# The convolution's h and C products of six channel sets, regrouped from 2 + 4x512 to 5x410 columns

### Which function is being tuned?

```python
proj = jnp.einsum('bsd,de->bse', x, w_in)          # h_c, b_c, c_c, g_conv are column blocks of it
...
def causal_short_conv(u, w):
    s = u.shape[1]
    up = jnp.pad(u, ((0, 0), (CONV_K - 1, 0), (0, 0)))
    y = w[0] * up[:, 0:s]
    for j in range(1, CONV_K):
        y = y + w[j] * up[:, j:j + s]
    return y
...
conv = causal_short_conv(c_c * h_c, conv_w)
y_conv = jnp.einsum('bse,ed->bsd', (b_c * conv) * jax.nn.silu(g_conv), w_conv_out)
```

### What was edited?

The columns of `xP` and `xO` become one tile `xC` of 2080 columns per slice: the halo tokens lie in its columns 30 and 31, the own tokens from column 32 on. For sets 2 to 7 the 2050 columns are made in five pieces of 410, each an h job and a C job of 8 matmuls; sets 0 and 1 are made as before. The dependencies of the convolution's taps name the pieces that they read. All tiles behind `xC` move up by 480 bytes per partition.

```diff
-        xO = at("xO", take(32768), [128, 8, TOK], BF16)
-        xP = at("xP", take(32), [128, 8, 2], BF16)
+        o_x = take(8 * (TOK + 32) * 2)
+        xC = at("xC", o_x, [128, 8, TOK + 32], BF16)
+        xO, xP = xC[:, :, 32:TOK + 32], xC[:, :, 30:32]
...
         def hc_jobs(cc):
             u, ch, ci = ("hc", cc), chS[cc % NCH], cc % NCH
+            fifths = cc >= 2
+
+            def piece(i):
+                c0, n = 410 * i, 410
+                w = [("xO", w) for w in range(4) if c0 - 2 < 512 * w + 512 and c0 + n - 2 > 512 * w]
+                return xC[:, :, 30 + c0:30 + c0 + n], c0, n, w + ([] if i else ["xP"])
+
+            def h_fifth(i):
+                src, c0, n, nm = piece(i)
+                b = cmm(u, 0, src, slice(0, n), nm)
+                S.add("act", lambda e: e.activation(out=hS[i % 2][:, 0:n], in_=ps[b][:, 0:n], func=AF.Copy), writes=[("hS", i % 2)], banks=[b])
+
+            def c_fifth(i):
+                src, c0, n, nm = piece(i)
+                b = cmm(u, 128, src, slice(0, n), nm)
+                S.add("dve", lambda e: e.tensor_tensor(out=ch[:, c0:c0 + n], in0=ps[b][:, 0:n], in1=hS[i % 2][:, 0:n], op=ALU.mult),
+                      reads=[("hS", i % 2)], writes=[("chS", ci, HD[i])], banks=[b])
+
+            if fifths:
+                return [job(6.4, f, i) for i in range(5) for f in (h_fifth, c_fifth)]
...
-                cr, ac = [("chS", ci, d0), ("chS", ci, HD[w])], [("acc", i)]
+                cr, ac = [("chS", ci, HD[j]) for j in range(5) if 410 * j < d0 + 512 and 410 * j + 410 > d0 - 2], [("acc", i)]
+                if cc < 2:
+                    cr = [("chS", ci, d0), ("chS", ci, HD[w])]
                 S.add("act", lambda e: e.activation(out=acc[i][:, :], in_=ch[:, d0:d0 + 512], func=AF.Copy, scale=w2),
-                      reads=cr[0:1] + ["cst"], writes=ac)
+                      reads=cr + ["cst"], writes=ac)
```

More of the change, by code:

```diff
@@ L272, in build @@
         ys = [at(f"ys{i}", o_xh + 4096 * i, [128, DM], F32) for i in range(3)]
-        o_x = o_xh - 32 - 32768
         ys.append(at("ys3", o_x, [128, DM], F32))
@@ L687, in build @@
         run(v_jobs(0, 2, vpairs(2)[8:16]))
-        S.add("dve", lambda e: e.tensor_copy(out=xP[:, :, :], in_=xH[:, :, TOK - 2:TOK]), reads=[("xH", 3)], writes=["xP"])
+        S.add("dve", lambda e: e.tensor_copy(out=xP, in_=xH[:, :, TOK - 2:TOK]), reads=[("xH", 3)], writes=["xP"])
         run([job(8.0, k_job, 0, 0)])
```

### What did one profiled run look like?

The page is one execution under the profiler, slowest core; times in us unless marked ns, Lnnn a source line. Parts: engine busy times, 40 slices in busy tenths (PEclk is TensorE's granted clock), DMA queues, the critical chain, the costliest instruction groups (busy, mean ns, idle before and its releaser), DMA issues.

```text
span 933.4 us, 15614 instructions; the slowest of 8 cores (930.8 to 933.4 us)
## 1 busy us (share of the span) xinstructions
PE 902.7 (97%) x5904; PEld 501.7 (54%) x5904; DVE 464.9 (50%) x666; ACT 370.7 (40%) x545; POOL 73.0 (8%) x84
## 2 busy tenths in 40 slices
PE   2999999999999999999999999999999999999995
PEld 1787765458685866555544444444444444444442
DVE  3223454744465644664675455544833333333676
ACT  0102348852565335856662222222322222222575
POOL 4000000000000000000000000000000000000266
PEclk9999999999999999999999999999999999999998
DMA  9996112111200212111222122122196222200284
GB/s 130 159 165 90 24 24 34 25 23 24 47 13 1 41 29 35 23 20 28 46 46 46 25 44 46 25 39 40 24 195 162 35 38 39 40 1 1 97 287 181
DMA packets 21642, 55.83 MB, mean 60 GB/s; under 512 B 1728, under 2 KB 9920, under 8 KB 21184
## 3 DMA queue, kind: packets, MB, share of 16 engines
q0 software_dynamic: 16528, 36.97, 25.1%
q1 hardware_dynamic: 4752, 17.33, 5.3%
q10 hardware_dynamic: 288, 0.52, 0.1%
HBM read 83.39 MB, written 8.39 MB: 98 GB/s over the span
## 4 chain that ended last, share of the span: by engine, by line
PE 94%; DMA 2%; DVE 1%; issue 1%; ACT 1%; DVEq 0%; POOL 0%; ACTq 0%; POOLq 0%
PE pp L418 87%; PE pp L611 4%; PE pp L583 3%; DMA xO<-xo 2%; DVE ys L775 0%; ACT PT L589 0%; ACT Uacc L639 0%; DVE ob L833 0%; DVE PT L598 0%; DVE rz L643 0%; DVE Uacc L632 0%; ACT rz L641 0%; DVE ob L813 0%; ACT junk L792 0%; DVE aT L647 0%
## 5 line engine op out<-in xcount | busy, mean ns | idle before, releaser
L418 PE MATMUL pp<-xO,wr 128*128 128x512 bf16 x2432 | 538.8, 379 | 0.0
L418 PEld LDWEIGHTS pp<-xO,wr 128*128 128x128 bf16 x2432 | 234.8, 98 | 280.4 <-issue 4.2
L589 ACT ACTIVATE PT<-pp 128x1024 bf16<-128x1024 f32 x96 | 93.0, 1021 | 95.4 <-PE pp L583 87.7
L418 PE MATMUL pp<-wr,xO 128*128 128x256 bf16 x768 | 88.8, 278 | 17.1 <-DMA xO<-xo 17.1
L418 PEld LDWEIGHTS pp<-wr,xO 128*128 128x128 bf16 x768 | 81.7, 120 | 23.2 <-issue 17.2
L436 DVE CAST V<-pp 128x512 bf16<-128x512 f32 (+1 forms) x70 | 47.8, 683 | 93.0 <-PE pp L418 93.0
L338 POOL DMA_DIRECT2D wr<-ws x54 | 29.0, 537 | 758.1 <-PE pp L418 601.0
L749 DVE TENSOR_TENSOR mS<-pp,gcS 128x512 f32<-128x512 f32 x32 | 22.1, 691 | 116.1 <-PE pp L418 116.1
L632 DVE TENSOR_TENSOR Uacc<-Uacc,pp 128x512 f32<-128x512 f32 x64 | 52.8, 867 | 51.9 <-PE pp L611 51.6
L598 DVE TENSOR_TENSOR PT<-PT,mk_bf 128x1024 bf16<-128x1024 bf16 x96 | 65.4, 690 | 25.7 <-ACT PT L589 23.6
L452 ACT ACTIVATE KT<-pp 128x512 bf16<-128x512 f32 x72 | 41.5, 582 | 75.9 <-PE pp L418 75.7
(11 more groups left out here) (57 smaller groups left out, 661.4 us busy)
## 6 DMA issues: line engine op xcount, KB each, us to landing
wr<-ws POOLq DMA_DIRECT2D x42, 512.0 KB, 5.4
xt<-xtok SPq DMA_DIRECT2D x16, 512.0 KB, 5.4
out<-ob SPq DMA_DIRECT2D x15, 512.0 KB, 3.2
xO<-xo POOLq DMA_DIRECT2D x4, 1024.0 KB, 27.1
xH<-xh POOLq DMA_DIRECT2D x4, 1024.0 KB, 56.5
wr<-ws POOLq DMA_DIRECT2D x8, 384.0 KB, 5.5
wo<-wo POOLq DMA_DIRECT2D x2, 1024.0 KB, 19.6
wr<-ws POOLq DMA_DIRECT2D x4, 256.0 KB, 4.2
```

Of the source, the lines that this page charges most:

```text
L418: inst = e.matmul(ps[bank][:, c0:c0 + n], lhs[k], rhs[k], start=(k == 0), stop=(k == len(lhs) - 1))
L589: S.add("act", lambda e: e.activation(out=PT[h][:, :], in_=pp[h][:, :], func=AF.Exp), writes=[("PT", h)], banks=[2 * h, 2 * h + 1])
```

### How fast was the old version?

| | us |
|---|---|
| time, median of 3 runs | 934.45 (934.17 to 934.82) |
| the profiled execution's own time | 934.91 |
| its span, slowest core (the eight: 930.8 to 933.4) | 933.4 |
| TensorE busy in it | 902.7 (97%) |
| VectorE busy in it | 464.9 (50%) |
| ScalarE busy in it | 370.7 (40%) |

### What was expected?

TensorE was taken to bound the kernel where the change acts; 0.36 us less a set, 2.1 us over six sets, all on the path, gave 932.4 us, range 931.7 to 934.3.

### What happened to the run time?

Run time stayed within half a per cent, down by 0.25%.

The changed kernel takes 932.44 us (median of 10 runs), the kernel before 934.56 us in the same comparison. The ratio is 0.9975, with a 95% interval of 0.9964 to 0.9985: faster by 0.25%, 2.3 us of 934.5, give or take about 1 us. Three of the ten runs of the changed kernel came out at 1018 to 1096 us, with a lower granted clock on the cores of one die; they are in its median and not in the ratio.

The account below looks back on a forecast made before the run.

Parts of the forecast that it names:

- What bounds the stretch: Convolution rounds: TensorE bounds, busy 97% of the span and 94% of the last-ending chain; ScalarE idles before each bank it reads.
- The price of the halo: h and C products of a set: 16 two-column matmuls cost 0.40 us a set, 25 ns a matmul.
- What comes back: h and C products after the change: about 173 ns per 410-column matmul, so 80 pieces take 13.86 us a set.
- The sum: h and C products: 13.86 us against 14.22 before, 0.36 us less a set, 2.1 us over six sets, all on the path.
- The way to a slower kernel: Reads off even boundaries, slices 4160 bytes apart, cost TensorE 9 ns a matmul, ending at about 936.6 us; slower given 0.10.
- The copies and products of the other engines: After the matmuls: as many copies and multiplies as before, shorter in all but the halo's place, by engines that wait for TensorE.
- idle time of 1.6 to 2.9 us before each bank: ScalarE in the convolution rounds: said to sit idle this long before each bank that it reads.

### Why was the prediction right?

The main cause: in each of six channel sets, TensorE ran 16 matmuls of two columns, and each held it 25 ns. The change has their columns computed by matmuls that are long enough to pay by the column. With the halo's matmuls left out a round took 27.63 us in place of 28.03, and with them issued twice 28.43, so they cost 0.40 us a set; the changed kernel takes 27.68 us. It got back 0.35 us a set, 2.1 us in all, out of the 2.3 us (1.4 to 3.4) that the ratio of 0.9975 makes of 934.5 us. Forecast was 932.4 us, measured 932.44 us. That the two agree to 0.1 us is luck, since the timed runs settle the gain to about 1 us only; what bears the forecast out is its mechanism, and the 0.35 us a set.

- What bounds the stretch: the forecast said TensorE alone. The chain of waits from 485 to 660 us is matmuls without a break in both kernels, and the granted clock there is the full one in both, so every nanosecond saved there came off the end.
- The price of the halo: forecast 0.40 us a set, 25 ns a matmul, read from two distances between copies. Leaving it out and doubling it gave 0.40 us each. The Trainium skill, on its page "TensorE: Matmul & The Clock Gate", section "Back-to-back issue gap", gives a floor of about 25 ns for matmuls of 1 to 64 columns; the trace agrees at two columns, with 25 ns. Where a run cut the pieces into one of 58 and four of 498 columns, the 58 took 27 ns, a little above that floor.
- What comes back: the forecast drew a line through matmuls of 256 columns (109 ns) and of 512 (216 ns) and read 173 ns at 410. The changed kernel shows 2.77 us for 16, 173 ns. The line holds a fixed part of about 2 ns a matmul (2 x 109 - 216). As an estimate from it, the 16 matmuls a set that the changed kernel runs beyond those of the kernel without a halo cost 16 x 2 ns, and the halo's two columns in 16 matmuls 0.42 ns each: 0.05 us together, which is what it was seen to stay above that kernel.
- The sum: forecast 0.36 us a set and 2.1 us, measured 0.35 us and 2.1 us.
- The way to a slower kernel: the forecast feared that pieces that start off the even boundaries, in slices 4160 bytes apart, are read more slowly, and set 4.5 ns a matmul as the point at which nothing would be left. The five pieces start at columns 30, 440, 850, 1260 and 1670 of the tile, and their matmuls cost what the line gives, to about 1 ns. No run read 410 columns from a window's start, so this rests on the line; pieces of 498 columns from other such starts lie on it too, with 210 ns. The new tile, with its wider slices and the old pieces, took 934.57 us against 934.28, ratio 1.0004. No such cost is seen here.
- The copies and products of the other engines: forecast to be free. VectorE's busy time moved by 0.2 us, ScalarE's by 0.2 us, and TensorE waited for neither. The forecast's idle time of 1.6 to 2.9 us before each bank leaves out the halo's own copy, with 0.90 us, and the first round, where ScalarE starts late behind a table load; neither changed the outcome.

The forecast gave only 0.57 to a gain of over 0.2%, since 2.1 us is just above 1.9 us and an error of 1 ns in each of 480 matmuls would have moved it to the other side. The doubt was in the reads at odd places; nothing in the trace before showed that they are free, the 173 ns of the changed kernel's own matmuls did. The timed runs alone don't settle that the gain is over 0.2%: their interval reaches down to 0.15%. The 2.1 us of the repeated rounds are 0.22%.

### What carries over to other kernels?

A matmul of a few columns, with its weight load, has a floor, 25 ns here, which 58 columns fill. Where TensorE sets the end, a short remainder that must be computed in a chain of its own is best widened at the cost of its neighbours until the columns pay for it: 58 + 4 x 498 and 5 x 410 were equally good, 2 + 4 x 512 lost 0.35 us a set.

Price such a change by distances between ends of jobs, seen where a waiting engine starts, and not by the durations of the records. When the whole time moves by a quarter of a per cent, a stretch that repeats inside one trace (here five whole rounds on eight cores, equal to 0.01 us) tells variants apart that the timed runs can't.

### What did the runs show of the hardware?

The duration that the profile gives for a short matmul is far from what it costs. Instructions on the halo tile in the kernel before (engine, operation, how many, ns min/median/max, first and last start):

```profile
L418 PE MATMUL pp<-xP,wr x128: 163/163/178, 444.4 to 632.7; 128*128 128x2 bf16 x128
```

Taken at 163 ns, a set's 16 would cost 2.6 us; they cost 0.40 us, since their records overlap. The timeline of TensorE around one halo shows it, 16 records within 0.54 us and 0.40 us from the first start to that of the next window's first matmul:

```profile
576.27 0.54 PE L418 MATMUL pp<-xP,wr 128*128 128x2 bf16 x16
576.67 1.02 PE L418 MATMUL pp<-xO,wr 128*128 128x512 bf16 x4
```

Each matmul of this kernel comes with a weight load of its own (5904 of either). Whether the 25 ns are the matmul's or its load's, no run here tells apart.

That records overlap holds less strongly at 512 columns, 379 ns in the records against 216 ns from end to end:

```profile
L418 PE MATMUL pp<-xO,wr 128*128 128x512 bf16 x2432 | 538.8, 379 | 0.0
```

The fear that reads of the moving operand from starts other than a window's cost time was not borne out: 173 ns at 410 columns, on the line through 109 ns at 256 and 216 ns at 512.
